# HGRN by chunks of 32 tokens, with level, state and output products on quarters of the TensorE array

**Trace summary.** How to read it: one execution, slowest core, us unless ns; L and a number is a source line. 1 busy time by engine, 2 the same in 40 slices (tenths; PEclk the granted TensorE clock), 3 DMA queues, 4 the chain that set the end, 5 groups by cost and what they waited for, 6 DMA issues and landing times.

```text
span 2149.7 us, 32463 instructions
## 1 busy us (share of the span) xinstructions
PE 2117.6 (99%) x11141; PEld 1732.7 (81%) x11141; DVE 1235.7 (57%) x1905; ACT 989.0 (46%) x1493; POOL 9.3 (0%) x12
## 2 busy tenths in 40 slices
PE   7999999999999999999999999999999999999998
PEld 6877777778888888888878777777888888888887
DVE  7866677656665544443378666766566555444432
ACT  5667744545444333322256676455544443233223
POOL 1000000000000000000000000000000000000000
PEclk9999999999999999999999999999999999999999
DMA  6222232234333333333352222322343333333331
GB/s 175 69 77 72 69 65 74 66 93 116 105 109 98 98 94 95 98 93 98 84 133 64 70 78 68 72 67 67 94 120 106 109 97 94 96 96 98 95 95 65
DMA packets 373265, 195.30 MB, mean 91 GB/s; under 512 B 29693, under 2 KB 367209, under 8 KB 373097
## 3 DMA queue, kind: packets, MB, share of 16 engines
q1 hardware_dynamic: 368568, 185.29, 31.0%
q10 hardware_dynamic: 4528, 7.87, 1.1%
HBM read 191.03 MB, written 2.10 MB: 90 GB/s over the span
## 4 chain that ended last, share of the span: by engine, by line
PE 87%; DVE 6%; issue 3%; ACT 3%; DMA 1%; DVEq 0%; ACTq 0%; SPq 0%
PE PS L622 25%; PE PS L624 24%; PE PS L623 24%; PE PS L879 1%; PE PS L807 1%; PE PS L704 1%; PE PS L918 1%; PE PS L702 1%; PE PS L703 1%; PE PS L899 1%; DVE wL L1432 1%; PE PS L834 1%; PE PS L836 1%; DVE dec L1597 1%; PE PS L884 1%
## 5 line engine op out<-in xcount | busy, mean ns | idle before, releaser
L1037 ACT ACTIVATE wH<-raw 128x1024 fp32r<-128x1024 f32 (+3 forms) x382 | 377.1, 989 | 829.7 <-PE PS L624 780.2
L622 PE MATMUL PS<-hH,wH 128*128 128x512 f32 x1680 | 664.5, 396 | 4.1 <-DVE st L1627 2.3
L624 PE MATMUL PS<-hH,wL 128*128 128x512 f32 x1680 | 654.4, 390 | 0.0
L623 PE MATMUL PS<-hL,wH 128*128 128x512 f32 x1680 | 654.3, 389 | 0.0
L1432 DVE TENSOR_TENSOR wL<-raw,wH 128x1024 fp32r<-128x1024 f32 (+3 forms) x382 | 432.1, 1132 | 179.1 <-ACT wH L1037 178.3
L622 PEld LDWEIGHTS PS<-hH,wH 128*128 128x128 f32 x1680 | 315.4, 188 | 75.5 <-issue 3.5
L623 PEld LDWEIGHTS PS<-hL,wH 128*128 128x128 f32 x1680 | 315.5, 188 | 66.6 <-issue 2.9
L624 PEld LDWEIGHTS PS<-hH,wL 128*128 128x128 f32 x1680 | 315.3, 188 | 66.2
L1396 DVE TENSOR_TENSOR gate<-PS,rh 128x512 f32<-128x512 f32 x92 | 63.6, 691 | 179.5 <-PE PS L624 178.3
L624 PE MATMUL PS<-fH,wL 128*128 128x512 f32 x352 | 136.9, 389 | 0.0
L622 PE MATMUL PS<-fH,wH 128*128 128x512 f32 x352 | 136.9, 389 | 0.0
(11 more groups left out here) (360 smaller groups left out, 2961.4 us busy)
## 6 DMA issues: line engine op xcount, KB each, us to landing
raw<-in_w_in SPq DMA_DIRECT2D x106, 512.0 KB, 3.9
raw<-in_ffn_w_in SPq DMA_DIRECT2D x88, 512.0 KB, 3.8
raw<-in_xa_w_kv SPq DMA_DIRECT2D x32, 512.0 KB, 3.9
raw<-in_ffn_w_out SPq DMA_DIRECT2D x32, 512.0 KB, 3.5
raw<-in_w_mix_out SPq DMA_DIRECT2D x16, 512.0 KB, 3.6
raw<-in_xa_w_q SPq DMA_DIRECT2D x16, 512.0 KB, 3.9
raw<-in_xa_w_o SPq DMA_DIRECT2D x16, 512.0 KB, 3.6
raw<-in_ffn_w_out SPq DMA_DIRECT2D x16, 384.0 KB, 3.1
```

Of the source, the lines that this page charges most:

```text
L622: nc.tensor.matmul(o, w0, xh(k0 + k), start=(first and k == 0), stop=False)
L623: nc.tensor.matmul(o, w0, xl(k0 + k), start=False, stop=False)
L624: ins = nc.tensor.matmul(o, w1, xh(k0 + k), start=False, stop=(last and k == kts - 1))
L1037: nc.scalar.activation(weights_of(n, wH, NS), weights_of(n, raw, NR), ACT.Copy).then_inc(*did("scalar", "hi", n))
```

**Timings so far.**

- time, median of 3 runs (lowest, highest): 2152.28 us (2151.81, 2152.45)
- time of the profiled execution, its span: 2152.07 us, 2149.7 us
- TensorE matmuls (PE), busy: 2117.6 us (99%)
- TensorE weight loads (PEld), busy: 1732.7 us (81%)
- VectorE (DVE), busy: 1235.7 us (57%)
- ScalarE (ACT), busy: 989.0 us (46%)
- chain that ended last, share of TensorE: 87%
- granted TensorE clock, mean: 0.997

**Reference program.**

```python
def step(state, xs):
    qc, kc, vc, lfc = xs
    b = jnp.cumsum(lfc, axis=2)
    o_inter = jnp.einsum('bhck,bhkv->bhcv', qc * jnp.exp(b), state)
    diff = b[:, :, :, None, :] - b[:, :, None, :, :]
    decay = jnp.exp(jnp.where(causal[None, None, :, :, None], diff, -jnp.inf))
    attn = jnp.einsum('bhtk,bhtsk,bhsk->bhts', qc, decay, kc)
    o = o_inter + jnp.einsum('bhts,bhsv->bhtv', attn, vc)
    b_last = b[:, :, -1:, :]
    new_state = jnp.exp(b_last[:, :, 0, :])[..., None] * state + \
        jnp.einsum('bhsk,bhsv->bhkv', kc * jnp.exp(b_last - b), vc)
    return new_state, o
```

**Modification.** Chunks have 32 tokens instead of 64, so there are 16 and not 8, and the levels within one are 16, 8, 4, 2, 1. The log decays keep blocks of 64 (`BL`), whose tables now have 7 sections of 64 columns instead of 8. The level products write 32 x 32 results on the four column quarters of the array and all go to one bank, with one mask product and one reduction. The state products take 32 rows each, on the four row quarters, into four banks instead of two. The state tile holds 8 states in a ring. The output products run first all from the states (128 x 32 tiles), then all from `attn` (32 x 32 tiles), where two groups of each alternated before.

```diff
@@ -31,8 +31,9 @@
 KT = DM // P
 TT = T // P
 QR, KVR, NOPE, ROPE, VD, HA = 384, 256, 64, 32, 64, 8
-HG, CH = 4, 64
-NCH = T // CH
+
+HG, CH, BL = 4, 32, 64
+NCH, NBL = T // CH, T // BL
 XH, XD = 4, 256
 FF = 2816
 FT = FF // P
@@ -61,13 +62,13 @@
 
 
 
-LEVELS = [32, 16, 8, 4, 2, 1]
+LEVELS = [16, 8, 4, 2, 1]
 NL = len(LEVELS)
 CUM, SUF = NL, NL + 1
...
@@ -785,7 +789,7 @@
                             pe.wait_ge(*after(l, "segM"))
                         for c in range(4):
                             o = take(l, ("hg_exp", h, half, c), ("dec", h, half, c))
-                            nc.tensor.matmul(o, lfS[half][:, c, :], segM[:], start=True, stop=True).then_inc(*did("tensor", "hg_exp", h, half, c))
+                            nc.tensor.matmul(o[:, 0:(NL + 2) * BL], lfS[half][:, c, :], segM[:], start=True, stop=True).then_inc(*did("tensor", "hg_exp", h, half, c))
                     elif kind == "hg_attn":
 
                         h, half = step[1:]
@@ -797,44 +801,52 @@
 
                         pe.wait_ge(*after(l, "dec_all", h, half))
 
+                        o = take(l, ("hg_attn", h, half), ("attn_m", h, half))
                         for i in range(2):
-                            o = take(l, ("hg_attn", h, half, i), ("attn_m", h, half, i))
                             for n in range(NL + 1):
-                                for e in range(2):
-                                    c = 2 * i + e
-                                    tok = slice((4 * half + c) * CH, (4 * half + c + 1) * CH)
-                                    k_, q_ = (dec[:, n, c, :], dec[:, n, c, :]) if n < NL else (hk[:, h % 2, tok], hq[:, h % 2, tok])
-                                    ins = nc.tensor.matmul(o[e * CH:(e + 1) * CH, n * CH:(n + 1) * CH], k_, q_, start=True, stop=True)
-                            ins.then_inc(*did("tensor", "hg_attn", h, half, i))
+                                for c in range(4):
+                                    t0_ = (4 * i + c) * CH
+                                    tok = slice(half * T // 2 + t0_, half * T // 2 + t0_ + CH)
+                                    d = dec[:, min(n, NL - 1)].rearrange("p b t -> p (b t)")[:, t0_:t0_ + CH]
+                                    k_, q_ = (d, d) if n < NL else (hk[:, h % 2, tok], hq[:, h % 2, tok])
+                                    col0 = (i * (NL + 1) + n) * CH
+                                    ins = nc.tensor.matmul(o[c * CH:(c + 1) * CH, col0:col0 + CH], k_, q_, start=True, stop=True)
+                        ins.then_inc(*did("tensor", "hg_attn", h, half))
                     elif kind == "hg_state":
 
                         h, half = step[1:]
 
-                        o = [take(l, ("hg_state", h, half, q), ("st", h, half)) for q in range(2)]
+                        o = [take(l, ("hg_state", h, half, q), ("st", h, half)) for q in range(4)]
 
                         pe.wait_ge(*after(l, "suft", h, half))
-                        for c in range(4):
-                            i, q = c // 2, slice((c % 2) * CH, (c % 2 + 1) * CH)
-                            ins = nc.tensor.matmul(o[c % 2][:, i * P:(i + 1) * P], suft[q, i, :], hvt[q, h % 2, 2 * half + i, :],
+
+                        for c in range(8):
+                            i, q = c // 4, slice((c % 4) * CH, (c % 4 + 1) * CH)
+                            ins = nc.tensor.matmul(o[c % 4][:, i * P:(i + 1) * P], suft[q, i, :], hvt[q, h % 2, 2 * half + i, :],
                                                    start=True, stop=True)
                         ins.then_inc(*did("tensor", "hg_state", h, half))
                     elif kind == "hg_out":
                         h, half = step[1:]
                         if half == 0:
                             ob_bank = take(l, ("hg_out", h), ("o_n", h), keep=True)
+
+
+
+                        ready = [("st", h, half), ("attn", h, half)]
+                        pe.wait_ge(*after(l, *max(ready, key=lambda x: mark.get(x, (0, 0, 0))[2])))
                         for i in range(2):
                             ii = 2 * half + i
-                            pe.wait_ge(*after(l, "attn", h, half, i))
-                            if i == 0:
-                                pe.wait_ge(*after(l, "st", h, half))
-
-                            rows_ = [slice(c * CH, (c + 1) * CH) for c in range(2)]
-                            for c, r in enumerate(rows_):
-                                if 2 * ii + c:
-                                    nc.tensor.matmul(ob_bank[r, ii * P:(ii + 1) * P], qcum[:, half, i, r], st[:, 2 * ii + c, :], start=True, stop=False)
-                            for c, r in enumerate(rows_):
+                            for c in range(4):
+                                if 4 * ii + c:
+                                    r = slice(c * CH, (c + 1) * CH)
+                                    nc.tensor.matmul(ob_bank[r, ii * P:(ii + 1) * P], qcum[:, half, i, r], st[:, (4 * ii + c) % 8, :],
+                                                     start=(i == 0 or 4 * ii + c == 4), stop=False, skip_group_check=True)
+                        for i in range(2):
+                            ii = 2 * half + i
+                            for c in range(4):
+                                r = slice(c * CH, (c + 1) * CH)
                                 ins = nc.tensor.matmul(ob_bank[r, ii * P:(ii + 1) * P], attn[r, i, :], hvt[r, h % 2, ii, :],
-                                                       start=(2 * ii + c == 0), stop=True)
+                                                       start=False, stop=True, skip_group_check=True)
                         ins.then_inc(*did("tensor", "hg_out", h, half))
                     elif kind == "hg_norm":
                         h = step[1]
...
+                        nc.scalar.activation(hlf[:, :, 0, :], t0[:].rearrange("p (c t) -> p c t", t=BL), ACT.Copy).then_inc(*did("scalar", "lfH", h))
                     elif kind == "hg_exp":
                         h, half = step[1:]
                         for c in range(4):
...
@@ -1580,20 +1592,20 @@
                             .then_inc(*did("vector", "lf", h))
                     elif kind == "f_4":
                         h = step[1]
-                        low(l, hlf[:, :, 1, :], t0[:].rearrange("p (c t) -> p c t", t=CH), hlf[:, :, 0, :], ("lfH", h), "lfL", h)
+                        low(l, hlf[:, :, 1, :], t0[:].rearrange("p (c t) -> p c t", t=BL), hlf[:, :, 0, :], ("lfH", h), "lfL", h)
                     elif kind == "hg_exp":
                         h, half = step[1:]
                         dve.wait_ge(*after(l, "dec", h, half, 3))
                         dve.wait_ge(*after(l, "hk", h))
-                        V.tensor_copy(eb[:, half, :], dec[:, CUM, :, CH - 1]).then_inc(*did("vector", "eb", h, half))
-                        tok = slice(4 * half * CH, 4 * (half + 1) * CH)
+                        V.tensor_copy(eb[:, half, :], dec[:, CUM].rearrange("p b (c t) -> p (b c) t", t=CH)[:, :, CH - 1]).then_inc(*did("vector", "eb", h, half))
+                        tok = slice(half * T // 2, (half + 1) * T // 2)
                         q_, k_ = (t[:, h % 2, tok] for t in (hq, hk))
                         flat = lambda n: dec[:, n].rearrange("p c t -> p (c t)")
                         V.tensor_tensor(flat(SUF), flat(SUF), k_, ALU.mult).then_inc(*did("vector", "dec_k", h, half))
 
                         for n, w in enumerate(LEVELS):
                             d = flat(n).rearrange("p (b two w) -> p b two w", two=2, w=w)
-                            kq = bass.AP(hkq, (h % 2) * 2 * T + 4 * half * CH, [[4 * T, P], [2 * w, 4 * CH // (2 * w)], [T + w, 2], [1, w]])
+                            kq = bass.AP(hkq, (h % 2) * 2 * T + half * T // 2, [[4 * T, P], [2 * w, T // 2 // (2 * w)], [T + w, 2], [1, w]])
                             V.tensor_tensor(d, d, kq, ALU.mult).then_inc(*did("vector", "dec_l", h, half, n))
                         dve.wait_ge(*after(l, "eb", h, half))
                         V.tensor_tensor(qcum[:, half].rearrange("p i t -> p (i t)"), flat(CUM), q_, ALU.mult).then_inc(*did("vector", "dec_all", h, half))
@@ -1603,28 +1615,27 @@
                             dve.wait_ge(*after(l, "hg_out", *((h, 0) if half else (h - 1, 1))))
                         else:
                             dve.wait_ge(sem("mask_in"), l * 16 + 16)
-                        for i in range(2):
-                            dve.wait_ge(*after(l, "hg_attn", h, half, i))
-                            dve.wait_ge(*own(l, "vector"))
-                            V.tensor_tensor(mprod[:], mask[:], bank("hg_attn", h, half, i)[:, 0:(NL + 1) * CH].rearrange("p (n t) -> p n t", t=CH),
-                                            ALU.mult).then_inc(*did("vector", "attn_m", h, half, i))
-                            dve.wait_ge(*own(l, "vector"))
```

(52 more changed lines are left out.)

**Effect.** New time over old: 0.9971, so close to no change.

The changed kernel takes 2146.32 us (median of 9 runs, 2145.52 to 2146.72) where the kernel before takes 2152.28 us (9 runs). The ratio is 0.9971, with a 95% interval of 0.9962 to 0.9979: 6.0 us faster. The profiled execution has a span of 2144.8 us against 2149.7 us, at a granted clock of 0.997 in both.

A forecast was written before the change was run, and what follows sets the result against it. The prediction took TensorE, busy 99% of the span, as the bound. Level products +6, output products -2, exponents -1.7 and bank wait +10 summed to about +12 us: 2164 us, range 2150 to 2179.

The forecast's parts named there:

- the price of a level pass: Level products on TensorE: 96 passes per half head at 22 ns instead of 56 at about 31 ns, +6 us.
- the strongest way to the other side: Level passes overlap four at a time (-4 us), VectorE hides the bank wait, grouping saves -5 us, exponents -1.7 us: 2142 us.
- the bank wait: Exponent products after each first half's state products wait some 1.2 us for a PSUM bank, eight times: +10 us.
- Output products: Output products on TensorE: two groups by tile size instead of four save perhaps 0.15 us each time, -2 us.
- The exponents: Decay exponent products on TensorE: 448 columns instead of 512 save 0.1 us each time, -1.7 us.
- VectorE's cheaper mask product and reduction: On VectorE, two pairs become one and end earlier, but stand ahead of work waiting for TensorE and the weight split anyway.

**Why the prediction missed.**

The forecast was 2164 us, slower, with a range of 2150 to 2179; measured were 2146.3 us, 6.0 us faster than before and outside the range.

The main cause of the measured outcome is the level products. They fell from 1.78 to 0.96 us per half head, 13.1 us over the 16 of them, although their recorded passes grew from 56 to 96. The forecast had put them at +6 us.

**The step that failed: the price of a level pass.** The prediction took the 31 ns of a 64-column pass as close to what it costs to issue a weight load and a matmul, and set 22 ns for a 32-column pass, with nothing gained from placing passes side by side (that alone is +0.33 us a half head and +5.3 us in all, which it rounded up to +6). The runs show something else. One tile takes time by the size of its pass: with one column half used 14 times in a row, its passes of 64 columns started 58 ns apart; with one column quarter used 12 times in a row, its passes of 32 columns started 32 ns apart. Passes on different tiles run side by side: in the kernel before two passes started every 58 ns, in the changed one four every 32 ns. Taken over whole half heads, that is 31 and 9 ns a pass. So the change gained twice, by about half the time per pass and by four tiles at a time instead of two. 96 x 9 ns = 0.86 us, and with some 0.1 us until the next unit starts that is the measured 0.96. Averaged over such runs of 14 and 12 passes it was less, 45 and 23 ns a pass, because the first pass on the next tile started ahead of the last three on the old one.

The prediction had named the overlap only as the strongest way to the other side, four at a time down to 16 ns, -4 us. That side ended at 2142 us, near the measured 2146.3, but partly by luck: it gave the level products a third of their gain and took the bank wait as hidden, where 8.7 us of it stood in the profile.

The trace of before held two hints that the prediction did not use. In the level products themselves the last four passes of a bank all start within 0.07 us, as each lasts 0.22 us:

```profile
290.20 0.29 PE L807 MATMUL PS<-hkq 128*64 128x64 f32 x4
```

The single starts there come in pairs 7 ns apart, so 31 ns was not the least time between two of them. The other hint is in the score products of the other attention. Its timeline of TensorE, row halves and then row quarters:

```profile
442.31 1.55 PE L879 MATMUL PS<-kn,qn 64*128 64x384 f32 x6
...
444.95 0.93 PE L884 MATMUL PS<-sqs,qr 32*128 32x384 f32 x8
```

Six passes on row halves take 1.55 us from first start to last end, and eight passes with as many columns on row quarters take 0.93 us. The Trainium skill (page "TensorEngine Tiling (Array Packing)", section "Key Properties") says that different tiles can load weights and multiply in parallel; the runs agree, 23 ns a pass on average with 12 in a row on one quarter, against 9 ns for the same passes with the quarters in turn.

**Output products: right direction, size too small.** Forecast -2 us, measured -5.3 us. Two groups by tile size instead of four was the main part. With the four groups put back the output products cost 4.2 us more (and the kernel 2.3 us), because a group of 8 passes took 0.35 us and one of 16 only 0.57 us. The Trainium skill (same page and section) says that a change of tiling mode drains the engine. The trace fits that: about 0.13 us a group do not scale with its passes. The quarters made the other 1.1 us, with more than twice as many passes (30 instead of 14 in the first half of a head).

**The exponents: right.** Forecast -1.7 us for 448 columns instead of 512. Where no wait comes between, the four exponent products take 0.81 us up to the start of the next unit, against 0.91 us before (from the starts in the two traces). That is 0.1 us a half head and 1.5 us in all. With their waits they went from 19.5 to 26.3 us, so the waits in and behind them grew by some 8.3 us.

**The bank wait: right, and slightly too large.** Forecast was that the exponent products behind the state products of each head's first half would wait some 1.2 us for a PSUM bank, which the state products hold until the last state update, 10 us in all. The profile shows exactly this wait, 8 times, 8.7 us together. Releasing each bank with the update that reads it last made the kernel 4.8 us faster (2141.55 us), so the wait was a real loss.

**What was not in the sum: waits that a faster TensorE runs into.** The wait of the state products for ScalarE's copy of `suft` (the transposed keys with their decay, which they read) grew from 2.3 to 5.7 us, and one of 2.1 us for the split of the next head's log decays (`hlf`) is new, while one of 2.3 us for the state updates went. These waits are slack that slow level products had covered: with the level products slowed by 24.0 us of TensorE's time the kernel lost only 14.5 us, and both waits were gone. For `hlf` the seven or eight state updates ahead of it in VectorE's queue, 38.9 us of work instead of 16.7 us over the kernel, may play a part as well; that share was not measured. The claim that VectorE's cheaper mask product and reduction would not hide the bank wait held, since the wait came as computed.

The corrected sum: -13.1 (levels) - 5.3 (outputs) + 6.8 (exponents and bank wait) + 3.7 + 2.2 (waits for `suft` and `hlf`) + 0.2 (state products) = -5.5 us, and the span fell by 4.9 us.

**What to carry to other kernels.**

Before pricing small matmuls on parts of the array, find out which tile follows which: a pitch measured while tiles alternate is the price of a pass divided by the overlap, not a floor, and the loop that changes the tile fastest is worth a factor of 2.6 here. Group the products by tile size. When a faster stage holds more PSUM banks of a rotation, compute from the timeline when its last reader ends, and mark each bank as free with its own last reader instead of the last of the group.

**What the runs showed of the hardware.**

- Float32 passes with a 128 x 32 tile and 32 moving columns, each with its own weight load, started every 32 ns on one quarter. When four quarters took turns, four started every 32 ns, and over a half head a pass took 9 ns. The Trainium skill (page "TensorE: Matmul & The Clock Gate", section "Wait — 56ns, not 53.3ns?") gives about 25 ns as the least from start to start, however few the columns. On one quarter the trace lies above it, with 32 ns; for tiles that take turns the measurement decides, and it is well below.
- Passes with a 128 x 64 tile and 64 moving columns started every 58 ns on one half, and two every 58 ns with two halves in turn. The loop order was worth less than the full overlap of two and four: 45 against 31 ns a pass, a factor of 1.5, with halves, and 23 / 9 = 2.6 with quarters.
- State products on row quarters, 16 passes of 128 columns, took 10.5 us over the kernel, where 8 passes on row halves took 10.3 us: twice the passes at almost the same time.
- Changing the tile size cost about 0.13 us a time in the output products, and 32 fewer changes were worth 4.2 us of TensorE's time and 2.3 us of the kernel's.
